# Adding expert rows, weighted on the way out of PSUM, into the residual's rows in DRAM, with the down product one expert behind

**Profile.** The page is one execution under the profiler, slowest core; times in us unless marked ns, Lnnn a source line. Parts: engine busy times, 40 slices in busy tenths (PEclk is TensorE's granted clock), DMA queues, the critical chain, the costliest instruction groups (busy, mean ns, idle before and its releaser), DMA issues.

```text
span 906.6 us, 15450 instructions
## 1 busy us (share of the span) xinstructions
PE 829.3 (91%) x5319; PEld 573.5 (63%) x5320; DVE 331.0 (37%) x608; ACT 200.2 (22%) x295; POOL 153.5 (17%) x241
## 2 busy tenths in 40 slices
PE   7999999999999999998998999999999999878850
PEld 6888878888888888895554555455545555434420
DVE  3799996841555246257111101111011111010107
ACT  4633435141542224141000000000000000000003
POOL 4231801000230000010311122112211122211100
PEclk9999999999999999999999999999999999999985
DMA  8693321833234938558999999999999999999966
GB/s 263 130 195 97 115 71 21 173 94 97 90 94 146 418 130 309 226 207 330 399 417 422 419 421 422 424 423 425 423 422 425 421 422 426 422 423 426 420 249 241
DMA packets 71744, 265.19 MB, mean 292 GB/s; under 512 B 29526, under 2 KB 30550, under 8 KB 54516
## 3 DMA queue, kind: packets, MB, share of 16 engines
q1 hardware_dynamic: 65428, 254.10, 73.9%
q0 software_dynamic: 6128, 10.45, 3.1%
q10 hardware_dynamic: 144, 0.02, 0.0%
HBM read 256.59 MB, written 16.52 MB: 301 GB/s over the span
## 4 chain that ended last, share of the span: by engine, by line
PE 75%; SPq 10%; DMA 6%; DVE 5%; issue 2%; ACT 1%; POOL 0%; DVEq 0%; POOLq 0%; ACTq 0%
PE ps L1070 35%; PE ps L465 19%; PE ps L481 10%; SPq L448 7%; DMA slot_x<-in_exp_w_gate 5%; PE ps L1055 2%; SPq L446 2%; PE ps L1047 1%; PE ps L471 1%; DVE pair L709 1%; DVE pair L704 1%; DMA ssm<-choice_rows 1%; DVE hl L754 1%; PE ps L1215 1%; PE ps L591 1%
## 5 line engine op out<-in xcount | busy, mean ns | idle before, releaser
L704 DVE TENSOR_TENSOR pair<-pair,ps 128x256 f32<-128x256 f32 x32 | 13.5, 421 | 338.7 <-PE ps L465 338.7
L1070 PE MATMUL ps<-h_hi,w_hi 128*128 128x512 f32 x280 | 109.2, 390 | 0.0
L1070 PE MATMUL ps<-h_hi,w_lo 128*128 128x512 f32 x280 | 109.0, 389 | 0.0
L1070 PE MATMUL ps<-h_lo,w_hi 128*128 128x512 f32 x280 | 108.9, 389 | 0.0
L1497 DVE TENSOR_TENSOR w_lo<-raw,w_hi 128x1024 fp32r<-128x1024 f32 x56 | 71.7, 1283 | 99.7 <-ACT w_hi L1301 99.0
L1301 ACT CAST w_hi<-raw 128x1024 fp32r<-128x1024 f32 x59 | 61.8, 1050 | 189.4 <-PE ps L1070 189.4
L465 PE MATMUL ps<-ssm,pair 128*64 128x256 f32 x832 | 94.5, 384 | 4.9 <-DMA ssm<-in_exp_w_gate 4.1
L465 PEld LDWEIGHTS ps<-ssm,pair 128*64 128x64 f32 x832 | 61.0, 139 | 42.5 <-issue 15.1
L768 ACT COPY late<-ps 128x512 f32<-128x512 f32 x35 | 20.5, 586 | 300.2 <-PE ps L481 300.2
L852 POOL DMA_INDIRECT choice_rows<-late,put_now x35 | 35.6, 1017 | 295.4 <-ACT late L768 245.8
L1070 PEld LDWEIGHTS ps<-h_hi,w_lo 128*128 128x128 f32 x280 | 52.5, 188 | 11.0
(11 more groups left out here) (334 smaller groups left out, 1217.2 us busy)
## 6 DMA issues: line engine op xcount, KB each, us to landing
ssm<-in_exp_w_gate SPq DMA_DIRECT2D x16, 2048.0 KB, 25.9
raw<-in_w_in SPq DMA_DIRECT2D x40, 512.0 KB, 4.0
au<-in_exp_w_up SPq DMA_DIRECT2D x8, 2048.0 KB, 28.7
ssm<-in_exp_w_up SPq DMA_DIRECT2D x8, 2048.0 KB, 24.9
ssm<-in_exp_w_down SPq DMA_DIRECT2D x8, 2048.0 KB, 25.2
hl<-in_exp_w_down SPq DMA_DIRECT2D x8, 2048.0 KB, 28.6
slot_x<-in_exp_w_gate SPq DMA_DIRECT2D x8, 2048.0 KB, 32.1
raw<-in_exp_w_down SPq DMA_DIRECT2D x8, 2048.0 KB, 31.2
```

Of the source, the lines that this page charges most:

```text
L704: nc.vector.tensor_tensor(act_cols, silu_cols, up_now, ALU.mult).then_inc(act_ready, 1)
L1070: t = nc.tensor.matmul(bank, lhs, rhs, start=k == 0 and n == 0, stop=k == 2 * count - 1 and n == 2)
```

**Starting point.**

| what | value |
|---|---|
| time, median of 3 runs | 908.18 us (905.06 to 909.02) |
| profiled execution: time, span of its instructions | 908.32 us, 906.6 us |
| mean granted TensorE clock | 0.980 |
| PE (TensorE) busy | 829.3 us, 91% of the span |
| DVE (VectorE), ACT (ScalarE), POOL (GpSimd) busy | 331.0, 200.2, 153.5 us |
| moved by DMA | 265.19 MB, mean 292 GB/s |
| the chain that ended last, by engine | PE 75%, SyncE's queue 10%, DMA 6%, DVE 5% |

**Computes.**

```python
# t: (512, 1024); w_gate, w_up: (32, 1024, 512); w_down: (32, 512, 1024); all float32
combine = einsum('tk,tke->te', e_w, one_hot(global_idx, 32))     # two weights per token
out = zeros_like(t)
for e in range(32):
    y = (silu(t @ w_gate[e]) * (t @ w_up[e])) @ w_down[e]
    out = out + combine[:, e:e + 1] * y
return rmsnorm(x + out, norm_final_g)
```

**Change tried.** The expert's rows are weighted when ScalarE copies them from PSUM, by a weight for each slot and block that TensorE makes with a second product of one-hot tables. GpSimd's puts then add these rows to the half rows of the residual in DRAM (`compute_op=ALU.add`), in place of writing them to rows of their own. A put waits until the put before it has landed. The tail reads 512 rows once and goes straight to the norm; the read of the residual near the loop's end is gone. In the loop, the down product of expert e-1 now follows gate and up of expert e on TensorE, the activation of e-1 is turned between gate and up of e, and SyncE reloads in the order gate, up of e, down of e-1. Gathers of second blocks and puts are issued one expert later. The tables of row numbers are made by two operations in place of five, after the first activation product.

```diff
-    x3_d = nc.dram_tensor("residual_rows", (T, D), F32, kind="Internal").ap()
-    res_d = nc.dram_tensor("choice_rows", (4 * T, W), F32, kind="Internal").ap()
+    x3_d = nc.dram_tensor("sum_rows", (T, D), F32, kind="Internal").ap()
+    x3_halves = x3_d.rearrange("t (h n) -> (t h) n", h=2)
...
-            def reload(e, w):
+            def reload(e, w, kinds):

                 flag, before = second_of(sp, e - SETS)
-                for kind in KINDS:
+                for kind in kinds:

                     sp.wait_ge(done[kind], e - SETS + 1)
                     sp.wait_ge(second_done, before * 3 + flag * DONE[kind] + 3)
                     sp.sem_inc(passed, 1)
                     weights(sp, w, kind, e, ew_in[w][kind])

-            with sp.Fori(1, NE // SETS) as i:
-                for w in range(SETS):
-                    reload(i * SETS + w, w)
+            def reloads(i):
+                for w in range(1, SETS):
+                    reload(i * SETS + w, w, KINDS[0:2])
+                    reload(i * SETS + w - 1, w - 1, KINDS[2:3])
+
+            reload(SETS, 0, KINDS[0:2])
+            with sp.Fori(1, NE // SETS - 1) as i:
+                reloads(i)
+                reload(i * SETS + SETS, 0, KINDS[0:2])
+                reload(i * SETS + SETS - 1, SETS - 1, KINDS[2:3])
+            reloads(NE // SETS - 1)
+            reload(NE - 1, SETS - 1, KINDS[2:3])
...
-            through(NE - 3)
-            sp.dma_start(x3_end, x3_d.rearrange("(i p) d -> p i d", p=P)).then_inc(tail_in, 16)
...
             for i in range(NT):
-                for c in range(2):
-                    sp.dma_start(picked_rows(i)[:, D * c:D * (c + 1)],
-                                 res_d.rearrange("(t c h) n -> t c (h n)", c=2, h=2)[i * P:(i + 1) * P, c]).then_inc(picked[i][c], 16)
+                sp.dma_start(x3_end[:, i], x3_d[i * P:(i + 1) * P]).then_inc(final_in[i], 16)
...
             down(0, B_RES[0]).then_inc(done["down"], 1)
+            pe.wait_ge(block_ready, 2)
+            for j in range(2 * NT):
+                t = nc.tensor.matmul(bank[:, P:P + NB], slot_hot[:, j], block_hot[:, j], start=j == 0, stop=j == 2 * NT - 1)
+            t.then_inc(weights_full, 1)
...
-                for kind, bank in (("gate", B_GATE), ("up", B_UP)):
-                    pe.wait_ge(ew_in[w][kind], nth * 16 + 16 * (PARTS if w == 2 else 1))
-                    if kind == "gate":
-                        pe.wait_ge(xgT_ready, e + 1)
-
-                    hidden(xgT, w, kind, bank, pe if half and kind == "up" else None, nth * 16 + 16).then_inc(done[kind], 1)
-
-
+                pe.wait_ge(ew_in[w]["gate"], nth * 16 + 16 * (PARTS if w == 2 else 1))
+                pe.wait_ge(xgT_ready, e + 1)
+                pe.wait_ge(silu_ready, e)
+                hidden(xgT, w, "gate", B_GATE).then_inc(done["gate"], 1)
+                if not first:
+                    pe.wait_ge(act_ready, e)
+                    turn_act().then_inc(at_full, 1)
+                pe.wait_ge(ew_in[w]["up"], nth * 16 + 16 * (PARTS if w == 2 else 1))
+                hidden(xgT, w, "up", B_UP, pe if half else None, nth * 16 + 16).then_inc(done["up"], 1)
                 pe.wait_ge(xg_in[after], gathers * 16)
-                turn_x(pe, xg[after], 0, 2)
-                pe.wait_ge(act_ready, e + 1)
-                turn_act().then_inc(at_full, 1)
-                turn_x(pe, xg[after], 2, 4).then_inc(xt_full, 1)
+                turn_x(pe, xg[after]).then_inc(xt_full, 1)
+                if not first:
+                    back(e - 1, (w - 1) % SETS, nth * 16 if w == 0 else nth * 16 + 16, 1)
+
+            def back(e, w, loads, ahead):
+                half = w == SETS - 1
                 pe.wait_ge(actT_ready, e + 1)
-                pe.wait_ge(ew_in[w]["down"], nth * 16 + 16)
-                if not first:
+                pe.wait_ge(ew_in[w]["down"], loads)
+                if not isinstance(e, int) or e > 1:
                     pe.wait_ge(res_ready, e - 1)
-                down(w, B_RES[w % 2], pe if half else None, nth * 16 + 16).then_inc(done["down"], 1)
-                second_block(e, w)
-
-            def second_block(e, w):
+                down(w, B_RES[w % 2], pe if half else None, loads).then_inc(done["down"], 1)
+                second_block(e, w, ahead)
+
+            def second_block(e, w, ahead):
                 flag, before = second_of(pe, e)
                 with pe.If(flag > 0):
...
                     pe.wait_ge(xg2_in, before * 16 + 16)
-                    pe.wait_ge(xgT_ready, e + 2)
+                    pe.wait_ge(xgT_ready, e + 2 + ahead)
+                    if ahead:
...
                     pe.wait_ge(act2_ready, before + 1)
-                    turn_act().then_inc(at2_full, 1)
+                    turn_act(act2_).then_inc(at2_full, 1)
                     pe.wait_ge(actT2_ready, before + 1)
                     pe.wait_ge(res2_ready, before + 1)
                     down(w, B_RES2).then_inc(second_done, 1)
...
                 turn(w, w, 0, (w + 1) // 2, w == 1)
             with pe.Fori(1, NE // SETS) as i:
...
                 for w in range(SETS):
                     turn(i * SETS + w, w, i, i * 2 + (w + 1) // 2, False)
+            pe.wait_ge(act_ready, NE)
+            turn_act().then_inc(at_full, 1)
+            back(NE - 1, SETS - 1, NE // SETS * 16, 0)

...
-            turn(0, True)
-            with v.Fori(1, NE) as e:
-                turn(e, False)
+            def slot_weights():
+                hot = (P, 2 * NT, NB)
+                then(nc.vector.tensor_tensor(block_hot, iot[:, 0:NB].unsqueeze(1).to_broadcast(hot),
+                                             R["blk"].unsqueeze(2).to_broadcast(hot), ALU.is_equal))
+                nc.vector.tensor_tensor(block_hot, block_hot, wts[:].unsqueeze(2).to_broadcast(hot),
+                                        ALU.mult).then_inc(block_ready, 1)
+                v.wait_ge(weights_full, 1)
+                nc.vector.tensor_copy(slot_w, ps[:, place["tok"][0], P:P + NB]).then_inc(slot_w_ready, 1)
+
+            product(0, True)
+            bank = full(v, "tok")
+            nc.vector.tensor_scalar(idx_u[:], bank[:, 0:NB], 0.5, half_of, ALU.mult, ALU.add).then_inc(idx_ready, 1)
+            nc.vector.tensor_scalar(put_u[:], bank[:, 0:NB], empty_of, None, ALU.add).then_inc(out_of("tok"), 1)
+            turned_act(0)
+            turned_rows(1)
+            slot_weights()
+            second_block(0)
+            product(1, False)
+            turned_rows(2)
+            turned_act(1)
+            with v.Fori(2, NE) as e:
+                product(e, False)
+                turned_rows(e + 1)
+                second_block(e - 1)
+                turned_act(e)
+            second_block(NE - 1)
...
-                for c in range(2):
-                    v.wait_ge(picked[i][c], 16)
-                    nc.vector.scalar_tensor_tensor(x3_end[:, i], picked_rows(i)[:, D * c:D * (c + 1)], wts[:, NT * c + i:NT * c + i + 1], x3_end[:, i],
-                                                   ALU.mult, ALU.add).then_inc(sums_ready, 1)
-                    v.wait_ge(sums_ready, 2 * i + c + 1)
-
...
-                nc.scalar.copy(dst, ps[:, bank]).then_inc(ready, 1)
-
-            def turn(e, b, nth, first):
+                weight = slot_w[:, e:e + 1] if isinstance(e, int) else slot_w[:, bass.ds(e, 1)]
+                nc.scalar.activation(dst, ps[:, bank], ACT.Copy, scale=weight).then_inc(ready, 1)
...
+            def front(e):
                 act.wait_ge(done["gate"], e + 1)
...
-                if first:
-                    act.wait_ge(second_known, 2)
-                results(res[b], B_RES[b], done["down"], e + 1, res_ready, res_stored[b], nth if nth is None else nth * 16)
+
+            def back(e, b, nth, ahead):
+                results(res[b], B_RES[b], e, done["down"], e + 1, res_ready, res_stored[b], nth if nth is None else nth * 16)
                 flag, before = second_of(act, e)
...
-            for e in range(2):
-                turn(e, e, None, e == 0)
-            with act.Fori(1, NE // 2) as i:
+            front(0)
+            act.wait_ge(second_known, 2)
+            act.wait_ge(slot_w_ready, 1)
+            back(0, 0, None, 0)
+            front(1)
+            front(2)
+            back(1, 1, None, 1)
+            front(3)
+            back(2, 0, 1, 1)
+            with act.Fori(2, NE // 2) as i:
                 for b in range(2):
-                    turn(i * 2 + b, b, i, False)
+                    front(i * 2 + b)
+                    back(i * 2 + b - 1, 1 - b, i - 1 + b, 1)
+            back(NE - 1, 1, NE // 2 - 1, 0)
...
-                g.indirect_dma_start(res_d, bass.IndirectOffsetOnAxis(ap=put_now[:, side:side + 1], axis=0),
-                                     src, None, bounds_check=4 * T - 1, oob_is_err=False).then_inc(signal, 16)
+                g.indirect_dma_start(x3_halves, bass.IndirectOffsetOnAxis(ap=put_now[:, side:side + 1], axis=0),
```

(137 more changed lines are left out.)

**Estimate beforehand.** Weight transfers were taken to bound the kernel (DMA share 1.01 at 423 GB/s). From 908.2 us, minus 12.5 (tail) and 1.5 (loop's end), plus 10 (adds) and 1 (put behind put), came 905 us; range 893 to 930 us.

**After the run.** Run time went up by 0.8%.

The changed kernel takes 915.01 us (median of 4, 912.59 to 916.26) against 908.60 us beside it: a ratio of 1.008, 95% interval 1.006 to 1.010. It is slower, by 6.4 us.

What follows compares the result with a forecast made beforehand.

Steps and rivals of the forecast that it cites:

- the same chance as faster: Whole kernel: faster by over 0.5% 0.37, within 0.5% 0.26, slower 0.37.
- the loop's new order: Down product one expert behind: next to nothing gained in the loop, some 1.5 us saved at its end.
- the size of the adds: Puts in the loop: an add also reads its destination, 10 us more on top of some 11 us for expert rows.
- The tail: Last put's landing to the end, 26.9 us: halved reads and no weighted sums leave some 14 us, 12.5 us saved.
- a load issued a little sooner or later lands at the same time: Weight loads in the loop: the gate load releasing the last expert was 42.14 us on its way, so issue time hardly matters.
- fewer products behind the last bytes: Loop's end: fewer products are left on TensorE after the last weights land, some 1.5 us saved.
- The waits of the puts: End of the loop: a put behind a put adds about 1 us.
- The way to slower that was named: Loop: 35 waiting puts, 12 us each to land, 35 times 13.5 are 473 us against some 440; about 935 us.

**Why the prediction of 905 us was wrong.**

The prediction was 905 us: 12.5 us saved in the tail, 1.5 saved at the loop's end, 10 lost to the adds, 1 lost by the puts' waiting. The time was 915.0 us against 908.6: 3 us faster were forecast, 6.4 us slower were measured. The range, 893 to 930 us, held the time, and slower had been given the same chance as faster, so what failed is the sum. Two of its terms did: the loop's new order, which cost time in place of giving some, and the size of the adds.

**Main cause.** The adding puts took from the loop more than the tail gained. In a loop whose weight transfers keep all DMA engines full, a put that adds cost about 0.38 us more of all 16 engines, some twice a plain one, and there are 35. With plain puts in the changed kernel, all else the same, it took 900.6 us instead of 915.0, and the loop's rate went from 415 back to 423 GB/s. With the adds put alone into the kernel before (into filled rows) it took 916.9 us, 9.2 above the same kernel with plain puts.

**The tail was right.** 12.5 us were forecast, 12.0 measured: 26.9 us from the last put's landing to the end became 14.9.

**The adds were right in kind and too small.** 10 us were forecast, from the time of plain puts on the queue, by doubling it. The traces with and without the add show 11.9 us to the last copy and 0.6 more until the put had landed; the medians differ by 14.4, so this term missed 2.5 us by the traces and 4.4 by the medians. By engine time 35 times 0.38 are 13 us: an adding put took rather more than twice a plain one. The Trainium skill says in "Collectives: The Full Stack", under "The bandwidth ceiling", that a ReduceScatter is slower because its add needs two source reads on the same ring and not because of the adding. The doubled engine time per put agrees with that: a half row of 2,048 bytes took 176 ns when it was added, where plain packets of 2,052 bytes took 87 ns and of 4,096 bytes 161. No run here separates the read from the addition.

**The step that failed first is the loop's new order.** The prediction gave it 1.5 us of gain at the end and nothing elsewhere; put alone into the kernel before, it cost 2.65 us, so this term missed 4 us. (With plain puts in the changed kernel all terms but the adds' are left: 13 us of gain were forecast for them, 7.6 measured.) It reasoned that "a load issued a little sooner or later lands at the same time". That holds with 42 us of backlog, at the end, but not in the first microseconds of reloading, where loads landed 9 to 11 us after issue and no backlog stood behind them. There the new order makes down of expert 4 wait behind gate of expert 5, a buffer that is free later, and the queue runs dry: 278 GB/s from 430 to 440 us where 364 to 419 had been moved. The new order alone had moved 0.8 MB less than the kernel before by 450 us, and that much was still missing at 800 us: 1.8 us. With down of expert 4 put back to its old place the changed kernel took 910.5 us in place of 915.0. At the other end the forecast counted fewer products behind the last bytes; but the last two down loads now come behind the last gate, both products with them, and the first waits 1.7 us for its weights to land: what is left of the 2.1 us by which the last copy came later, 0.3 to 1.1 us.

**The waits of the puts were about right.** 1 us was forecast, and the stretch from the last copy to the last landing grew by 1.7, from 4.5 to 6.2 us; with plain puts that waited just as much it was already 5.6. Not in the forecast at all were 0.5 us by which the last copy came later in the changed kernel with plain puts than with the new order alone in the kernel before (877.8 and 877.3 us). The two differ by the weights made ahead of the loop, which take TensorE 2.0 us near 434 us, and by the puts' waiting. By 450 us the former had moved some 0.2 MB less, 0.5 us, which points to the weights; no run tests it.

**The way to slower that was named did not happen.** It was that 35 puts, each behind the last, would pace the loop if one took 12 us to land. They took 10.8, and GpSimd did wait for them, but TensorE waited for weights, and with plain puts, which also waited one for another, the kernel took 900.6 us. The 935 us given for this way lie above the range's own end, and the sum behind them is not shown: 473 us in a loop of 440 add 33 us, which is 941 us with the old tail and 929 with the shorter one. The waits view of the changed kernel, 480 to 880 us (total us, times, longest):

```profile
POOL put_now L887 <- DMA sum_rows<-late,put_now: 177.7, 26, 7.8
...
PE ps L467 <- DMA ssm<-in_exp_w_gate: 7.8, 3, 3.3
```

By the profiled spans: -12.0 for the tail, +2.1 for the order, +11.9 for the adds until the last copy, +0.5 for the weights or the waiting puts, and +1.7 from the last copy to the last landing make +4.2, of the 4.3 seen.

**What to carry to other kernels.**

Where DMA is full, price a change by the engine time it adds to the queue, not by bytes written: here an add into DRAM cost the engines about twice what a put did, whether or not anything waited for it. And a reload order that is harmless under a backlog must still be looked at where there is none, when the first buffers come free: what the queue missed there, 0.8 MB, was still missing 350 us later. A tail that shrinks by 12 us is worth doing if the same sums are not moved into the stage that sets the time.

**What the runs showed that was not expected.**

- A sum needs the old value of its destination, but no read of it appears among the bytes. The page of the profile gives 252.40 MB read from HBM with adding puts and with plain ones in the changed kernel, and 10.46 and 10.45 MB on the software queue; only the packets (8,368 and 6,128, and their sizes) and the queue's share of time (4.6% and 3.1%) tell them apart. So the moved GB/s falls by 2% while the engines are as busy.
- An adding put costs GpSimd more to issue, 1.61 us against 1.01 for a plain one (means of 35), and gathers that share the queue land later with it: 10.9 us against 8.4, from 500 to 700 us.
